# A mixer's projection blocks placed between the steps of its delta-net chain, and one root and reciprocal for all heads of a norm

**Profile.** The page is one execution under the profiler, slowest core; times in us unless marked ns, Lnnn a source line. Parts: engine busy times, 40 slices in busy tenths (PEclk is TensorE's granted clock), DMA queues, the critical chain, the costliest instruction groups (busy, mean ns, idle before and its releaser), DMA issues.

```text
span 4618.1 us, 52668 instructions
## 1 busy us (share of the span) xinstructions
PE 3946.0 (85%) x20298; PEld 3465.2 (75%) x20298; DVE 2825.7 (61%) x4380; ACT 1833.0 (40%) x2767; POOL 2015.6 (44%) x1042
## 2 busy tenths in 40 slices
PE   7786764989888998999987877649998889999998
PEld 5565664778888997888765666546888889978886
DVE  3244578319886646777634345683298856378785
ACT  3432243323226763333334323443232267533332
POOL 3232122436775555454242221233477756445451
PEclk9997887999999999999988978879999999999999
DMA  2120010126886889999621100002277868799994
GB/s 103 59 69 10 14 41 5 69 96 221 263 259 235 297 309 347 357 351 350 224 85 60 64 1 28 28 5 91 93 244 256 257 230 319 279 373 347 357 348 172
DMA packets 270793, 844.71 MB, mean 183 GB/s; under 512 B 24880, under 2 KB 90576, under 8 KB 268112
## 3 DMA queue, kind: packets, MB, share of 16 engines
q1 hardware_dynamic: 196816, 572.87, 35.4%
q0 software_dynamic: 73728, 268.47, 16.1%
HBM read 736.39 MB, written 104.86 MB: 182 GB/s over the span
## 4 chain that ended last, share of the span: by engine, by line
PE 66%; DVE 21%; ACT 5%; DMA 4%; issue 2%; POOL 2%; SPq 0%; DVEq 0%; ACTq 0%; POOLq 0%
PE ps L758 22%; PE ps L698 15%; PE ps L480 10%; PE ps L738 4%; PE ps L671 4%; DVE mid L1143 4%; DVE back L1143 3%; ACT mid L807 2%; PE ps L502 2%; DVE resid L1268 1%; DVE mid L1229 1%; ACT back L807 1%; PE ps L574 1%; DVE mid L1194 1%; PE ps L582 1%
## 5 line engine op out<-in xcount | busy, mean ns | idle before, releaser
L698 PE MATMUL ps<-ring_r 128*128 128x384 f32 (+1 forms) x3712 | 1033.4, 352 | 98.0 <-POOL ring_r L1571 97.9
L698 PEld LDWEIGHTS ps<-ring_r 128*128 128x128 f32 x3712 | 699.1, 194 | 135.1 <-issue 90.6
L1571 POOL TENSOR_TENSOR ring_r<-ring,ring_r 128x1024 fp32r<-128x1024 f32 x232 | 575.4, 2481 | 460.7 <-ACT ring_r L1050 459.8
L758 PE MATMUL ps<-mid_r,back_r 128*128 128x512 f32 x2880 | 666.6, 392 | 20.0 <-DVE back_r L1386 20.0
L758 PEld LDWEIGHTS ps<-mid_r,back_r 128*128 128x128 f32 x2880 | 546.0, 190 | 135.5 <-DVE mid_r L1384 13.3
L698 PE MATMUL ps<-mid_r,ring_r 128*128 128x384 f32 (+1 forms) x1856 | 646.6, 348 | 0.0
L1543 POOL TENSOR_TENSOR ring_r<-ring,ring_r 128x1024 fp32r<-128x1024 f32 x96 | 235.0, 2450 | 484.2 <-ACT ring_r L817 484.2
L480 PE MATMUL ps<-resid_r,ring_r 128*128 128x512 f32 x1488 | 364.0, 405 | 81.8 <-DVE resid_r L1261 41.1
L480 PEld LDWEIGHTS ps<-resid_r,ring_r 128*128 128x128 f32 x1488 | 291.4, 197 | 156.4 <-issue 70.1
L1585 POOL DMA_INDIRECT resid<-in_vexp,back x128 | 238.9, 1866 | 364.5 <-DVE back L1391 361.4
L758 PE MATMUL ps<-ring_r,back_r 128*128 128x512 f32 x1728 | 396.9, 389 | 0.0
(11 more groups left out here) (229 smaller groups left out, 7310.3 us busy)
## 6 DMA issues: line engine op xcount, KB each, us to landing
ring<-in_wstream SPq DMA_DIRECT2D x328, 512.0 KB, 3.9
mid<-in_vexp SPq DMA_DIRECT2D x160, 512.0 KB, 13.9
back<-in_wstream SPq DMA_DIRECT2D x96, 512.0 KB, 3.6
keys_dram<-back SPq DMA_DIRECT2D x256, 192.0 KB, 5.2
ring<-in_vexp SPq DMA_DIRECT2D x96, 512.0 KB, 9.1
gates_dram<-mid SPq DMA_DIRECT2D x6, 4096.0 KB, 16.2
gates_dram<-back SPq DMA_DIRECT2D x6, 4096.0 KB, 15.2
mid<-keys_dram SPq DMA_DIRECT2D x16, 1536.0 KB, 18.8
```

Source lines behind the costliest of these rows:

```text
L698: ins = pe.matmul(ps[:, n % 2, 0:T - lo_col], w, x_, start=k == 0 and i == 0, stop=k == KC - 1 and i == 2)
L758: ins = pe.matmul(ps[:, 2 + 2 * q + h, :], w, hf(page + h), start=b == 0 and i == 0, stop=b == NK - 1 and i == 2)
L1571: pool.tensor_tensor(hf(u_raw(n), 2), pg(u_raw(n), 2), hf(u_high(n), 2).bitcast(F32), ALU.subtract).then_inc(u_lo, 1)
```

**Old kernel.**

| quantity | value |
|---|---|
| time, median of 3 runs | 4621.41 us (4620.9 to 4622.23) |
| profiled execution, its own time | 4619.99 us |
| its span in the trace | 4618.1 us |
| PE busy | 3946.0 us (85%) |
| DVE busy | 2825.7 us (61%) |
| ACT busy | 1833.0 us (40%) |
| POOL busy | 2015.6 us (44%) |
| chain that ended last | PE 66%, DVE 21%, ACT 5%, DMA 4%, issue 2%, POOL 2% |
| mean granted TensorE clock | 0.929 of full speed |

**Reference program.**

```python
h = rmsnorm(x, norm_mix[l])
proj = h @ w_in                                   # (512, 1024) @ (1024, D_IN)
aq, ak, av, az, aa, ab, bq, bf, bi, bg, cx, cg, dq, dk, dv, dg, dlr = split(proj)
# A: conv + silu on q, k, v; l2norm of each head of q and k; chunked delta rule; gated norm
q, k = l2norm(q), l2norm(k)                       # t * rsqrt(sum(t * t) + eps), 4 heads each
o = chunk_gated_delta_rule(q, k, v, g, beta)      # triangular solves, then 4 steps in order
# B, D: chunked linear attention with a decay for each channel; gated norm
# C: conv, two block-diagonal gates, scan over the tokens, times gelu(cg)
def gated_head_rmsnorm(o, gate, w):               # A, B and D, for each of 4 heads
    return o * rsqrt(mean(o * o, -1) + EPS) * w * silu(gate)
x = x + concat([y_a, y_b, y_c, y_d]) @ w_out
x = x + peer_ffn(rmsnorm(x, norm_ffn[l]), ...)
```

**Modification.** In the program of TensorE, the gates of C stand behind 12 projection blocks in place of 24, and the chain of A starts behind 20 blocks; its first norm, decays, products and transposes have 16 projection blocks between them, its recurrence has one block in each of its four steps, and the four blocks of B's values stand around its head norm. The projection of the small rows stands behind 8 blocks. The order of the weights in the stream and the places where ScalarE moves blocks out follow. A norm sums with a weight that is one in a single column (`pick`), so that the sums of its 4 or 8 heads lie on 4 or 8 partitions of one PSUM bank; one root and one reciprocal are taken over them, and a matmul against a row of the identity spreads each head's row to all partitions in PSUM, where VectorE reads it as a factor. The head norm's factor for B is spread between the levels of D's attention, that for D inside the output projection. In the diff, `rows_of(page, n)` is the first n partitions of a page, `SUM_BANK` is 6, and `pick` is a 128 x 15 tile of zeros with ones in column 7.

```diff
-                for q in range(4):
+            def project_tokens(lo=0, hi=4):
+                for q in range(lo, hi):
...
-                t.take(tm_evac)
+                if hi == 4:
+                    t.take(tm_evac)
...
-            def transposes(src, use):
...
                     t.tell(ins, tr_done)
+                project(fill)
                 t.take(tr_used, 4)
...
-            def group_a():
+            def group_a(l):
                 qT, kT, vT = pg3(A_Q, NH), pg3(A_K, NH), pg3(A_V, NH)
+                project(2)
                 for m in range(8):
-                    t.take(asq_ready)
-                    ins = pe.matmul(ps[:, 6 + m % 2, :], ones[:, :], pg(A_X + m), start=True, stop=True)
-                    t.tell(ins, asum_done)
-                    if m >= 1:
-                        t.take(aroot_ready)
-                    if m % 2:
-                        project(1)
-                t.take(aroot_ready)
+                    t.take(osq_ready)
+                    ins = pe.matmul(ps[0:8, SUM_BANK, :], pick[:, 7 - m:15 - m], pg(A_X + m), start=m == 0, stop=m == 7)
+                t.tell(ins, osum_done)
+                project(2)
+                pe.wait_ge(oinv_ready, 4 * l + 1)
+                for m in range(8):
+                    if m >= 4:
+                        pe.wait_ge(o_scaled, 20 * l + m - 3)
+                    t.tell(pe.matmul(ps[:, 2 + m % 4, :], ident[0:8, m:m + 1].broadcast_to([8, P]), rows_of(A_VN, 8), start=True, stop=True), ospread_done)
+                project(2)
+                pe.wait_ge(o_scaled, 20 * l + 8)
...
                 t.tell(ins, bc_done)
+                project(2)
                 t.take(bc_used)
...
                         t.tell(ins, prod_done)
+                    project(1)
                     t.take(prod_used, 4)
-                transposes(kT, None)
-                transposes(vT, None)
+                transposes(kT, 2)
+                transposes(vT, 2)
...
                 t.tell(ins, bc_done)
+                project(2)
...
                     t.tell(ins, s_done)
+                    project(1)
                     t.take(s_ready)
...
-            def head_norm(sq=L_E, last=False):
+            def head_sums(l, j, sq=L_E):
+                pe.wait_ge(o_scaled, 20 * l + 8 + 4 * j)
                 for h in range(NH):
                     t.take(osq_ready)
-                    t.tell(pe.matmul(ps[:, 2 + h, :], ones[:, :], pg(sq + h), start=True, stop=True), osum_done)
-                if not last:
-                    t.take(oroot_ready, 4)
...
+                    ins = pe.matmul(ps[0:4, SUM_BANK, :], pick[:, 7 - h:11 - h], pg(sq + h), start=h == 0, stop=h == NH - 1)
+                t.tell(ins, osum_done)
+            def head_spread(l, j, heads, root):
+                pe.wait_ge(oinv_ready, 4 * l + j + 2)
+                for h in heads:
+                    if h >= 2:
+                        pe.wait_ge(o_scaled, 20 * l + 4 * j + h + 7)
+                    t.tell(pe.matmul(ps[:, 7 - h % 2, :], ident[0:4, h:h + 1].broadcast_to([4, P]), rows_of(root, 4), start=True, stop=True), ospread_done)
...
                 norm()
                 project(8)
-                project(16)
+                project_small(l)
+                project(4)
                 pe.wait_ge(small_loaded, 16 * (l + 1))
-                project_small(l)
                 group_c()
-                project(12)
-                project_tokens()
-                group_a()
-                head_norm()
+                project(8)
+                group_a(l)
+                project_tokens(0, 2)
+                head_sums(l, 0)
+                project_tokens(2, 4)
+                head_spread(l, 0, range(NH), L_QS)
                 project(4)
                 project_tokens()
-                gate_d()
+                gate_d(l)
                 linear(B_Q, LB_K, B_V, L_QS2)
-                head_norm(B_SQ)
-                linear(D_Q, D_K, D_V, D_QS2)
-                head_norm(last=True)
+                head_sums(l, 1, B_SQ)
+                def hgrn_spread(n):
+                    if n in (0, 4, 6):
+                        head_spread(l, 1, {0: (0, 1), 4: (2,), 6: (3,)}[n], B_ROOT)
+                linear(D_Q, D_K, D_V, D_QS2, hgrn_spread)
+                head_sums(l, 2)
                 out_projection(l)
-                norm()
+                norm(OUT_BANKS[0])
...
-            def head_norm(o, sq=L_E, root=L_QS):
+            def head_norm(o, sq=L_E, root=L_QS, between=None):
                 for h in range(NH):
                     f(pg(sq + h), pg(o + h), ACT.Square, osq_ready)
-                for h in range(NH):
-                    t.take(osum_done)
-                    f(pg(root + h), ps[:, 2 + h, :], ACT.Sqrt, oroot_ready, scale=1.0 / P, bias=eps_c)
+                if between:
+                    between()
+                t.take(osum_done)
+                f(rows_of(root, 4), ps[0:4, SUM_BANK, :], ACT.Sqrt, oroot_ready, scale=1.0 / P, bias=eps_c[0:4])
...
+                def a_evacs(lo, hi):
+                    evacs(l, hi - lo, lambda m, src: f(a_in[:, lo + m, 3:T + 3], src, ACT.Copy, evac_done))
+                def silus(dst, lo, hi):
+                    evacs(l, hi - lo, lambda m, src: f(pg(dst + lo + m), src, ACT.Silu, evac_done))
+                a_evacs(0, 4)
                 for g in range(4):
                     t.take(cgate_done)
                     f(pg(C_R + g), ps[:, 6, :], ACT.Sigmoid, bias=par("b_a", g))
                     f(pg(C_I + g), ps[:, 7, :], ACT.Sigmoid, cgate_evac, bias=par("b_x", g))
+                a_evacs(4, 8)
                 t.take(loga_ready)
                 f(pg(C_A, 4), pg(C_R, 4), ACT.Exp)
                 f(pg(YT + 12, 4), pg(C_R, 4), ACT.Tanh, cexp_ready, scale=-1.0)
+                a_evacs(8, 10)
                 t.take(cm_ready)
                 f(pg(C_R, 4), pg(C_R, 4), ACT.Sqrt, csqrt_ready)
-                softplus_tail(row_g, row_t, sp_ln)
...
-                    if m in (3, 5, 7):
-                        d_gate(m // 2 - 1)
-                d_gate(3)
-                ahead(l, 45)
-                t.take(qk_ready)
+                    f(pg(A_X + m), pg(A_Q + m), ACT.Square, osq_ready)
+                silus(YT, 0, 2)
+                t.take(osum_done)
+                f(rows_of(A_VN, 8), ps[0:8, SUM_BANK, :], ACT.Sqrt, oroot_ready, bias=eps_c[0:8])
+                silus(YT, 2, 4)
+                for m in range(8, 12):
+                    t.take(aconv_ready)
+                    f(pg(A_Q + m), pg(A_Q + m), ACT.Silu)
+                t.take(c_done)
+                silus(B_Q, 0, 2)
                 t.take(bc_done)
                 f(pg(A_EXPG, 4), ps[:, 2:6, :], ACT.Exp, expg_ready)
+                silus(B_Q, 2, 4)
                 t.take(dec_in)
                 f(pg(A_DEC, 4), pg(A_DEC, 4), ACT.Exp)
                 f(cols[:, 52:84], cols[:, 52:84], ACT.Exp, dec_exp)
+                silus(YT + 4, 0, 2)
+                def decays(lo, hi):
...
+                    if dst == A_KD:
+                        silus(YT + 4, 2, 4)
+                    else:
+                        decays(0, 2)
...
                 for n in range(7):
                     for b in range(NH):
                         t.take(lev_p)
                         f(pg(A_P + b), ps[:, 2 + b, :], ACT.Copy, lev_pc)
-                recurrence(A_V, True)
-                head_norm(A_V)
+                recurrence(A_V, True, lambda c: silus(YT + 12, c, c + 1))
+                head_norm(A_V, between=lambda: ahead(l, 41))
+                ahead(l, 43)
...
-            def norm_head(h, o, y, wname, root=L_QS):
+            def norm_rows(root=L_QS):
                 t.take(oroot_ready)
-                v(dve.reciprocal(pg(root + h), pg(root + h)))
-                stt(pg(o + h), pg(o + h), par(wname), pg(root + h), mul, mul)
+                v(dve.reciprocal(rows_of(root, 4), rows_of(root, 4)), oinv_ready)
+            def norm_head(h, o, y, wname):
+                t.take(ospread_done)
+                stt(pg(o + h), pg(o + h), par(wname), ps[:, 7 - h % 2, :], mul, mul, o_scaled)
...
                     v(dve.tensor_tensor_scan(row_g[:, q], ones[0:4, :], row_t[:, q], 0.0, mul, add), rows_done if c == NC - 1 else None)
+                def a_convs(lo, hi):
+                    for m in range(lo, hi):
+                        dve.wait_ge(evac_done, j0 + 9 + m + 1)
+                        conv(a_in[:, m, :], lambda k: par("conv_a", 4 * m + k), pg(A_Q + m), None, aconv_ready)
+                a_convs(0, 4)
...
+                t.take(cexp_ready)
...
+                t.take(csqrt_ready)
+                tt(pg(C_I, 4), pg(C_I, 4), pg(C_R, 4), mul)
+                for g in range(4):
+                    v(dve.tensor_tensor_scan(pg(C_X + g), pg(C_A + g), pg(C_I + g), 0.0, mul, add))
+                tt(pg(YT + 8, 4), pg(YT + 8, 4), pg(C_X, 4), mul, y_ready)
+                v(dve.memset(tmpc, 0.0), c_done)
+                t.take(oroot_ready)
```

(121 more changed lines are left out.)

13 lines of the change are left out of this document (5 added, 8 removed).

**Effect.** Run time went down by 3.9%.

The changed kernel takes 4438.95 us (median of 4 runs, 4436.71 to 4442.7), the kernel before 4621.82 us in the same session. The ratio is 0.9607, 95% interval 0.9595 to 0.9619, so the change saves 183 us. The profiled execution has a span of 4439.3 us against 4618.1 us.

A forecast was written before the change was run, and what follows sets the result against it. Each mixer alternates between TensorE-bound stretches and stretches bound by a TensorE, ScalarE and VectorE chain. Savings of 110 us a layer, 220 in both, gave 4401 us; 10 us taken off for the ring made 4411 us, range 4365 to 4470.

The forecast's parts named there:

- C's gates and A's chain: Gates: 12 later blocks hide the chain, 25 us saved; first norm to solve levels: 12 more blocks come in, 45 us saved.
- the chain's own matmuls: From 305 to 424 us: some 40 us of TensorE work beside 16 blocks (88 us).
- the eight reciprocals of the first norm: From 305 to 424 us: eight reciprocals of 3.35 us become one, within the 45 us saved.
- The recurrence: 22 us of blocks go into 42 us and lengthen it by about 12: 10 us saved a layer.
- A's head norm: B's values (22 us) fill the wait around it, and four reciprocals become one: 20 us saved a layer.
- The allowance for the ring: Two weight-ring slots in use where B's values follow each other, so TensorE may wait for loads: 10 us taken off.
- The attentions of B and D: Stay bound by VectorE (161.72 of 206 us busy), which loses three reciprocals of its chain: 10 us saved a layer.
- The strongest way to a slower kernel: Some 25 chain steps queue behind blocks, 5.5 us each: 137 us a layer, about 4675 us; slower given 0.03.

**Why the prediction was right, and the step that missed.**

The prediction was 4411 us with a range of 4365 to 4470 us; the kernel took 4438.95 us. It gave 105 us a layer, and 91 were there. The main cause of the gain is what it named: TensorE's waits in the mixer are filled with projection blocks that need nothing of the chain. Two experiments show its size. With the 16 blocks that stand between the steps of A's chain put together ahead of it, the time rose by 94 us, more than half of the gain, and TensorE waited 5.55, 10.14, 5.21 and 13.27 us in that chain of layer 0, at a granted clock of 0.63. With C's gates put behind 20 blocks instead of 12, the time rose by 32 us.

- **C's gates and A's chain** (forecast 25 and 45 us a layer): right in the sum. From the first block to the solve levels the traces of layer 0 show 68.3 us saved once the blocks that moved are allowed for. How they divide between the two was not measured against the old order; of the two runs just named, one lost 47 us a layer by the place of the chain's blocks, the other 16 us by that of the gates. One term came near by luck: the chain's own matmuls were put at 40 us, but the numbers given for it (64.60 us busy less four blocks at a clock of 0.74, 7.4 us each) make 35. The changed kernel has about 39 us, of which 10.9 us are the new spread, which the forecast did not name. The cause of one part was misjudged: the eight reciprocals of the first norm were named with the filling as a part of the saving, but with six of them left out of the kernel before, the levels came only 2.4 us earlier. TensorE waited there for ScalarE's roots and its moving out of results. That the eight roots became one was not tried alone, so its part in the gain is not known. The reciprocals would count in the new order: with the first norm's seven put back its spread waited 16.7 us.
- **The recurrence** (10 us a layer): right in kind, 7.0 us in layer 0, since four blocks of 21.8 us lengthened it from 39.5 to 54.3 us.
- **A's head norm** (B's values fill the wait and four reciprocals become one: 20 us a layer, less a 5 us allowance): this step missed. The stretch from the head norm to B's attention saved nothing (-1.8 us in layer 0). The forecast took its 26.2 us of idle time as one wait that blocks fill. The trace of the kernel before splits it, here by TensorE's instructions with their idle time in brackets:

```profile
544.62 3.70 PE L614 MATMUL ps<-mid,ones 128*128 128x512 f32 x8 [1.66 <-DVE back L1149]
550.02 11.19 PE L480 MATMUL ps<-resid_r,ring_r 128*128 128x512 f32 x48 [1.70 <-ACT mid L807]
573.54 7.10 PE L480 MATMUL ps<-resid_r,back_r 128*128 128x512 f32 x24 [12.32 <-POOL back_r L1543]
...
609.80 2.98 PE L621 MATMUL ps<-mid,wg 16*128 16x512 f32 x4 [1.97 <-ACT back L807]
612.71 6.09 PE L638 MATMUL ps<-back,mid 128*128 128x128 f32 x32
629.62 2.71 PE L638 MATMUL ps<-mid,back 128*128 128x128 f32 x11 [10.82 <-DVE mid L1143]
```

  The longest wait, 12.32 us, is for the weights of the next block. ScalarE makes their high half, and in program order it stood behind a wait for VectorE's clearing of a page, which VectorE did only behind the whole norm:

```profile
569.82 1.06 ACT L817 ACTIVATE back_r<-back 128x1024 fp32r<-128x1024 f32 x1 [14.67 <-DVE back L1485]
```

  In the kernel before with one reciprocal in each norm of four heads it was 2.19 us. The change clears the page ahead of the norm, and with B's values moved out of the norm again the wait did not return; so this one was not waiting for blocks to fill it. That the clearing's new place alone removes it is read from the code and was not tried. The last two waits, 12.8 us, stand behind the values of D, where no block is left to move. The changed kernel has them again, and with them two waits on the weight ring and a wait for ScalarE to move B's values out:

```profile
452.25 5.75 PE L507 MATMUL ps<-ring_r,resid_r 128*128 128x512 f32 x24 [1.69 <-POOL ring_r L1597]
...
465.80 12.78 PE L507 MATMUL ps<-ring_r,resid_r 128*128 128x512 f32 x48 [4.27 <-POOL ring_r L1597]
480.54 5.61 PE L639 MATMUL ps<-mid,cf 4*128 4x512 f32 x8 [1.97 <-ACT back L845]
...
533.68 3.19 PE L645 MATMUL ps<-mid,wg 16*128 16x512 f32 x4 [1.97 <-ACT back L845]
...
553.50 2.71 PE L662 MATMUL ps<-mid,back 128*128 128x128 f32 x11 [10.81 <-DVE mid L1185]
```

  Idle time fell only from 28.5 us (1.66 + 1.70 + 12.32 + 1.97 + 10.82) to 20.7 us (1.69 + 4.27 + 1.97 + 1.97 + 10.81), and the spread itself takes TensorE 5.6 us that the old norm did not. Two pairs of blocks behind waits also took 12.78 and 13.00 us at granted clocks of 0.87 and 0.85, where a pair takes 11.04 us at 1.00. With B's values moved behind the whole norm the kernel took 4450.94 us, so this filling is worth 12 us in both layers together, where filling and reciprocals had been put at 40.
- **The allowance for the ring** (5 us a layer for TensorE waiting for weights where B's values follow each other): right; the two waits are 1.69 and 4.27 us.
- **The attentions of B and D** (10 us a layer for three fewer reciprocals): they gave 17.5 us. VectorE, the bound there, was busy for 161.72 us before and 142.45 us after. Three reciprocals are 10.05 us of the 19.3; four products `ring<-ring,mid` with the gates fell from 6.9 to 2.8 us and the four scalings from 5.6 to 3.0 us, because two of the products and one of the scalings no longer ran into GpSimd's instructions (below). The forecast did not have this; by luck, the 7.5 us more than it gave make good a part of the 17 us that were missing at A's head norm.
- **The output projection** (nothing forecast): 4.5 us longer in layer 0, for D's spread now stands in it, in two pieces of 1.98 us.
- **The strongest way to a slower kernel** (chain steps queue behind whole blocks): it did not come. In A's chain only one wait over 1 us is left, 4.16 us.

The two parts of the change don't add up, and no single share can be given to each. With 15 of 20 reciprocals left out and the old order kept, 49 us were saved; with all 20 taken in the new order, which keeps the single roots and the spreads, 93 us were saved. Alone they make 142 us, together 183 us. In the old order some of them stood beside waits for other engines; in the new order those waits are gone, and a reciprocal more is one that TensorE's spread waits for. How much the recurrence and the output projection give in each alone was not tried; their figures are read from the traces of layer 0.

**What to carry to other kernels.**

Before counting idle time as a gain, split it by what ends each wait, and ask whether work that is free of the chain can still stand in front of that very wait: here waits with blocks in reach vanished, 12.8 us behind the last blocks stayed, and one of 12.3 us came of the order of instructions on two other engines and went without any filling. Blocks that fill a chain must reach the engine in time as well, so look at how many buffers of the weight ring are in use at that point. Filling and shortening a chain help each other: once the waits of other engines are covered, an operation that was hidden beside them is on the path.

**What the runs showed of the hardware.**

VectorE's reciprocal takes the same time on 4 partitions as on 128: 3341 ns for 4x512, 3342 ns for 8x512 and 3353 ns for 128x512. Putting the heads of a norm on partitions of one tile therefore divides its cost by the number of heads; the price is the spread, 1.8 us at half clock or 0.9 us at full clock for a head (7.19 and 3.69 us for the two matmuls of each of four heads).

A VectorE instruction with two inputs in SBUF that starts while GpSimd is inside one of its own can wait for it. From the kernel before, VectorE and then GpSimd (start, length):

```profile
760.12 2.78 DVE L1143 TENSOR_TENSOR ring<-ring,mid 128x512 f32<-128x512 f32 x1
...
759.98 2.36 POOL L1535 TENSOR_TENSOR back<-back,mid 128x1024 f32<-128x1024 f32 x1 [6.22 <-ACT mid L807]
```

The same product in the changed kernel, where the reciprocals ahead of it are gone and GpSimd is idle at that time:

```profile
677.62 0.69 DVE L1185 TENSOR_TENSOR ring<-ring,mid 128x512 f32<-128x512 f32 x1
...
672.33 2.32 POOL L1589 TENSOR_TENSOR mid<-back,mid 128x1024 f32<-128x1024 f32 x1 [6.23 <-ACT mid L845]
```

Before, it started 0.14 us after GpSimd's instruction and ended 0.56 us behind the latter's end (762.34 us), which is a full wait and then most of its own 0.69 us. The Trainium skill, page "SBUF — State Buffer", section "Who interferes with whom", says that a VectorE instruction with two inputs in SBUF contends with a GpSimd instruction that reads SBUF, and that the port pair they share is an exclusive lock; one with at most one SBUF input, outside VectorE's two-port modes, does not contend. The trace agrees with the first part (2.78 against 0.69 us). One of the four scalings before shows it too, with both of its inputs in SBUF; the other three began while GpSimd was idle and took 0.75 us each, as all four do in the changed kernel with their factor in PSUM. VectorE, then GpSimd:

```profile
799.45 3.30 DVE L1149 SCALAR_TENSOR_TENSOR mid<-mid,pc 128x512 f32<-128x512 f32 x1
...
797.71 4.49 POOL L1535 TENSOR_TENSOR mid<-back,mid 128x2048 f32<-128x2048 f32 x1 [13.20 <-PE ps L638]
```

For the second part the changed kernel has four products of a PSUM bank and a constant in SBUF:

```profile
652.03 2.87 DVE L1185 TENSOR_TENSOR mid<-ps,cf 128x512 f32<-128x512 f32 x4
...
653.44 2.81 POOL L1589 TENSOR_TENSOR mid<-back,mid 128x1024 f32<-128x1024 f32 x1 [1.12 <-issue]
```

The last two of them start at 653.5 and 654.2 us, inside GpSimd's instruction, and take 0.69 us each, which is what the same products take in the kernel before with GpSimd idle. The trace agrees here as well. None of the four scalings with their factor in PSUM starts inside a GpSimd instruction, so for these the factor's place shows nothing.
